# Starting attention inside the query projection of a two-layer decoder trunk

## The edit

The first two units' scores are issued after the third query piece, and the next two after the fourth. Each query piece is squared, summed and scaled by itself, the last two between units. The hidden layer of the compressed blocks now takes the blocks as weights (60 columns, keys and values side by side) and the 256 hidden channels as moving data; its result is turned by TensorE after GELU. GELU moves behind unit 4, the turned copies behind unit 6, the norm of the block keys to units 8 and 9, and the scores over blocks from unit 2 to unit 10 (`CMP_AT`). The value products of the blocks no longer begin each unit's accumulation; they close a group of eight units (`block_values`). The splits of `mixB` 0, 1 and 2 go behind units 2, 3 and 15. The position rows are made before job 2 of the feed-forward network instead of after it. The diff, cut:

```diff
     for j in range(FFN // 256):
+        if j == BIAS_AT:
+            job(("biasw",), 2 * (j % 2))
...
             return b, JBASE[b] + k + i * JPER[b]
 
...
+        CMP_AT = [10 + HB // 2 * ORDER.index(tt) for tt in range(TT)]
         units = [(tt, h) for tt in ORDER for h in range(HB)]
+        SPLIT_AT = (2, 3, 15)
 
         def pv_release(eng, u):
 
-            if u % 8 == 7:
-                filled(eng, ("OT", u // 8))
-            else:
-                eng.wait_ge(pv_done, u - u // 8 + 1)
+            eng.wait_ge(pv_done, u + 1)
 
...
-            add_squares(2)
             pool.wait_ge(rows_out, 16)
             pool.dma_start(BD, bass.AP(scratch, P - 1, [[HB * row - 1, P], [row, HB], [1, T]])).then_inc(bias_in, 16)
+            add_squares(2)
 
             pool.memset(KCZ, 0.0).then_inc(keys_zero, 1)
+            pool.wait_ge(keys_zero, 1)
+            pool.wait_ge(squares_added, 2)
+            pool.memset(GB, 0.0).then_inc(hid_zero, 1)
+            pool.wait_ge(hid_zero, 1)
...
+            def query_squares(b):
+
                 evacuated(act, ("qB", b))
                 if b >= 2:
                     act.wait_ge(keys_scaled, b - 1)
                 act.activation(qsq[:, 2 * b:2 * b + 2, :], QT[:, 2 * b:2 * b + 2, :], ACT.Square).then_inc(query_squared, 1)
-                if b == 0:
-                    refill(make_hi, act, ("qB", 0))
...
+            def query_factors(b):
+
                 k = filled(act, ("qsum", b))
...
+                v = qsq[:, 2 * b:2 * b + 2, :]
+                act.activation(v, ps[:, k, :].rearrange("p (c t) -> p c t", c=2), ACT.Ln, bias=eps[:, :], scale=1.0 / DH).then_inc(bank_free[k], 1)
                 evacuated(act, ("qsum", b))
-                v = qsq[:, 2 * b:2 * b + 2, :]
                 act.activation(v, v, ACT.Exp, scale=-0.5).then_inc(rs_b, 1)
...
-            for b in (1, 2, 3):
-                refill(make_hi, act, ("qB", b))
-            act.preload_act_table_set("gelu_apprx_tanh_and_others")
-            for s in range(2):
-                k = filled(act, ("hid", s))
...
+            def blocks_gelu():
+
+                act.preload_act_table_set("gelu_apprx_tanh_and_others")
+                act.wait_ge(hid_zero, 1)
+                k = filled(act, ("hid",))
+                act.activation(GB[0:G * NCMP], ps[0:G * NCMP, k, 0:HID], ACT.Gelu_apprx_tanh).then_inc(gelu_done, 1)
+                act.activation(GB[64:BOTH], ps[64:BOTH, k, 0:HID], ACT.Gelu_apprx_tanh).then_inc(bank_free[k], 1)
+                act.preload_act_table_set("natural_log_exp_and_others")
+
+            def blocks_spread():
+
+                k = filled(act, ("hidT",))
+                turned_hid = ps[:, k, 0:2 * P].rearrange("p (m n) -> p m n", m=2)
+                act.activation(GH[:, :, :], turned_hid[:, :, 0:G * NCMP], ACT.Copy).then_inc(gelu_done, 1)
+                for m in range(2):
+                    blocks = turned_hid[:, m, 64:BOTH].rearrange("p (g n) -> p g n", g=G)
+                    last = act.activation(GHV[:, m, :].rearrange("p (g h n) -> p g h n", g=G, h=HP),
+                                          blocks.unsqueeze(2).to_broadcast([P, G, HP, NCMP]), ACT.Copy)
                 last.then_inc(bank_free[k], 1)
-            act.preload_act_table_set("natural_log_exp_and_others")
-            k = filled(act, ("kc",))
-            act.activation(kcsq, ps[:, k, 0:G * NCMP], ACT.Square).then_inc(sq_b, 1)
-            act.activation(KCT, ps[:, k, 0:G * NCMP], ACT.Copy).then_inc(bank_free[k], 1)
+
+            def block_keys():
+
+                k = filled(act, ("kc",))
...
+            query_squares(0)
+            refill(make_hi, act, ("qB", 0))
+            query_squares(1)
+            query_factors(0)
+            query_squares(2)
+            query_factors(1)
             for s in range(len(units) + LAG):
                 if s < len(units):
                     w = P * (units[s][0] + 1)
...
+                if s == 1:
+                    query_squares(3)
+                    query_factors(2)
+                if s == 2:
+                    query_factors(3)
+                if s == 4:
+                    blocks_gelu()
+                if s == 6:
+                    blocks_spread()
+                if s == 7:
+                    block_keys()
+                if s == 8:
                     k = filled(act, ("kcsum",))
                     act.activation(kcsq, ps[:, k, 0:G * NCMP], ACT.Ln, bias=eps[:, :], scale=1.0 / DH).then_inc(bank_free[k], 1)
                     evacuated(act, ("kcsum",))
                     act.activation(kcsq, kcsq, ACT.Exp, scale=-0.5).then_inc(rs_b, 1)
+                if s in SPLIT_AT:
+                    refill(make_hi, act, ("qB", 1 + SPLIT_AT.index(s)))
...
+                if j == BIAS_AT:
+                    k = filled(dve, ("biasw",))
+                    dve.tensor_copy(biasrow, ps[0:HB, k, :]).then_inc(bank_free[k], 1)
...
-            k = filled(dve, ("biasw",))
-            dve.tensor_copy(biasrow, ps[0:HB, k, :]).then_inc(bank_free[k], 1)
...
+            def query_normed(b):
+
+                dve.wait_ge(rs_b, b + 3)
+                evacuated(dve, ("qB", b))
+                v = slice(2 * b, 2 * b + 2)
+                dve.scalar_tensor_tensor(QT[:, v, :], QT[:, v, :], cols[:, ROW_Q:ROW_Q + 1], qsq[:, v, :], ALU.mult, ALU.mult).then_inc(norm_b, 1)
...
-                query_scaled(s + 1)
-            query_scaled(3)
...
+            query_scaled(1)
+            query_normed(0)
+            query_scaled(2)
+            query_normed(1)
...
-            for n in range(3):
-                refill(make_lo, dve, ("qB", n + 1))
-                biased(n)
...
-                if s == 1:
+                if s == 9:
...
-                if s == 4:
+                if s == 8:
...
                     last.then_inc(bank_free[k], 1)
-                if 2 < s < len(units):
+                if s < len(units):
                     biased(s)
+                if s == 1:
+                    query_scaled(3)
+                if s == 2:
+                    query_normed(3)
                 if s in CMP_AT:
                     cmp_scores(CMP_AT.index(s))
...
+                if s == 1:
+                    query_normed(2)
+                if s in SPLIT_AT:
+                    refill(make_lo, dve, ("qB", 1 + SPLIT_AT.index(s)))
             pv_release(dve, len(units) - 3)
             input_lo(OT)
...
+                if j == BIAS_AT:
+                    pe.wait_ge(onehot_loaded, 16)
+                    b = free_bank(pe, ("biasw",))
+                    mm(ps[0:HB, b, :], tb[:, :], OH[:, 0:2 * T], True, True).then_inc(bank_full[b], 1)
...
             last.then_inc(bank_full[b], 1)
-            dense("qB")
-            for n in range(4):
+
+            def query_sum(n):
+
                 pe.wait_ge(query_squared, n + 1)
                 b = free_bank(pe, ("qsum", n))
                 mm(ps[:, b, :], halves, qsq[:, 2 * n:2 * n + 2, :], True, True).then_inc(bank_full[b], 1)
+
...
                     free_bank(pe, ("OT", u // 8))
-                evacuated(pe, ("PCT", tt))
-                evacuated(pe, ("vc",))
                 out_at = P * (h // 2 % 4)
-                mm(ps[:, b, out_at:out_at + P], VCZ[:, h // 2, :], PCT[:, tt, h // 8, :], True, False, skip_group_check=True)
                 for n in range(2):
...
-                                      PTB[:, (u + n) % 4, at:at + P], False, final, skip_group_check=True)
+                                      PTB[:, (u + n) % 4, at:at + P], u % 8 == 0 and br == 0 and s == 0, False, skip_group_check=True)
                             if final:
-                                last.then_inc(bank_full[b] if (u + n) % 8 == 7 else pv_done, 1)
-
-            for s in range(2):
-                pe.wait_ge(rc_ready, G * (s + 1))
-                b = free_bank(pe, ("hid", s))
-                for half in range(2):
-                    w = raw_arrived(pe, ("w1", 2 * s + half)).rearrange("p (k n) -> p k n", n=HID)
+                                last.then_inc(pv_done, 1)
...
+            def block_values(n):
+
+                tt, first = units[8 * n]
+                b = J[("OT", n)][0]
+                evacuated(pe, ("PCT", tt))
+                evacuated(pe, ("vc",))
+                for j in range(4):
+                    last = mm(ps[:, b, P * j:P * j + P], VCZ[:, first // 2 + j, :], PCT[:, tt, first // 8, :], False, True, skip_group_check=True)
+                last.then_inc(bank_full[b], 1)
+
+            project(("qB", 0), True)
+            project(("qB", 1), False)
+            query_sum(0)
+            project(("qB", 2), False)
+            query_sum(1)
+            pe.wait_ge(keys_copied, 16 * 4)
+            scores(0)
+            project(("qB", 3), False)
+            query_sum(2)
+            scores(2)
+            query_sum(3)
+            pe.wait_ge(rc_ready, 2 * G)
+            b = free_bank(pe, ("hid",))
+            for half in range(2):
```

(128 more changed lines are left out.)

## What the kernel has to compute

```python
q = rmsnorm(h @ w_q, q_gain) * 64 ** -0.5            # 16 heads of 64, 4 key groups
k_cmp = rmsnorm(gelu(blocks(k0) @ w1_k) @ w2_k, gk)  # 15 blocks of 32 tokens, stride 16
v_cmp = gelu(blocks(v0) @ w1_v) @ w2_v
pc = masked_softmax(q @ k_cmp.T + bias(dist_c), dist_c >= 0)
ps = masked_softmax(q @ k_slc.T + bias(dist), causal)   # 256 tokens: all blocks are selected
pw = masked_softmax(q @ k_win.T + bias(dist), causal)
o = g0 * (pc @ v_cmp) + g1 * (ps @ v_slc) + g2 * (pw @ v_win)
h = h + o @ w_out
h = h + sum over the top 2 of 8 experts of weight * swiglu(rmsnorm(h))   # 3584 hidden channels
```

## Baseline

| | before |
|---|---|
| median of 3 runs | 1443.01 us (1440.4 to 1443.49) |
| profiled execution, its own time | 1440.81 us |
| span of the profile | 1439.2 us |
| TensorE busy (matmuls) | 1380.9 us, 96% |
| VectorE busy | 433.9 us, 30% |
| ScalarE busy | 307.4 us, 21% |
| granted TensorE clock, mean | 0.984 |

### Its profile

One profiled execution on the slowest core, in us unless ns is written; L12 is line 12 of the kernel. 1 busy time (PEld: TensorE's weight loads), 2 busy tenths in 40 slices (PEclk: granted clock), 3 DMA queues, 4 the chain that ended last, 5 costly groups with the idle time before them and its releaser, 6 DMA issues.

```text
span 1439.2 us, 36218 instructions
## 1 busy us (share of the span) xinstructions
PE 1380.9 (96%) x16208; PEld 831.3 (58%) x16208; DVE 433.9 (30%) x646; ACT 307.4 (21%) x495; POOL 144.5 (10%) x215
## 2 busy tenths in 40 slices
PE   7999999999997799999999999999999999999995
PEld 7999999998895583343343343343343343344343
DVE  5985555555567730110110110110110110110120
ACT  5744543434545821000000000000000000000000
POOL 0600100001203705001001001001001001001001
PEclk9999999999997998999999999999999999999998
DMA  9853465557986056999999999999999999999993
GB/s 280 261 168 118 152 202 176 177 189 166 215 242 240 1 206 252 402 418 402 419 418 400 419 418 401 419 418 402 418 418 401 418 419 402 419 418 390 419 399 143
DMA packets 132786, 454.83 MB, mean 316 GB/s; under 512 B 12452, under 2 KB 74109, under 8 KB 132643
## 3 DMA queue, kind: packets, MB, share of 16 engines
q1 hardware_dynamic: 126386, 435.11, 78.0%
q0 software_dynamic: 6080, 17.37, 5.2%
q10 hardware_dynamic: 176, 0.14, 0.0%
HBM read 436.46 MB, written 14.55 MB: 313 GB/s over the span
## 4 chain that ended last, share of the span: by engine, by line
PE 86%; DMA 8%; DVE 3%; ACT 2%; issue 1%; POOL 0%; SPq 0%; POOLq 0%; ACTq 0%; DVEq 0%
PE ps L1647 85%; DMA more<-in_moe_w_gu 4%; DMA ring<-in_moe_w_down 3%; ACT x_hi L926 1%; DMA ring<-in_a_w_in 1%; DVE arena L1492 1%; DVE arena L1489 1%; DMA arena<-item_rows,arena 0%; ACT arena L1134 0%; PE ps L1951 0%; ACT x_hi L956 0%; DVE arena L1493 0%; ACT between L1155 0%; POOL arena L788 0%; PE ps L1759 0%
## 5 line engine op out<-in xcount | busy, mean ns | idle before, releaser
L1647 PE MATMUL ps<-more,arena 128*32 128x448 f32 x3456 | 330.0, 539 | 4.7 <-DMA more<-in_moe_w_gu 4.7
L1616 DVE TENSOR_TENSOR arena<-arena,ps 128x448 f32<-128x448 f32 x48 | 29.8, 621 | 769.6 <-PE ps L1647 765.4
L1647 PE MATMUL ps<-ring,arena 128*32 128x448 f32 x2688 | 258.7, 542 | 1.2 <-ACT arena L1201 1.2
L1647 PEld LDWEIGHTS ps<-more,arena 128*32 128x32 f32 x3456 | 105.1, 110 | 225.4 <-issue 212.1
L1647 PE MATMUL ps<-ring,between 128*32 128x256 f32 x3360 | 189.6, 379 | 0.5 <-DMA ring<-in_moe_w_down 0.4
L1647 PEld LDWEIGHTS ps<-ring,arena 128*32 128x32 f32 x2688 | 82.2, 110 | 168.3 <-issue 158.2
L522 DVE TENSOR_TENSOR w_lo<-ring,w_hi 128x2048 fp32r<-128x2048 f32 x67 | 153.5, 2294 | 77.8 <-ACT w_hi L516 77.7
L1647 PEld LDWEIGHTS ps<-ring,between 128*32 128x32 f32 x3360 | 105.2, 110 | 86.9 <-issue 7.8
L516 ACT ACTIVATE w_hi<-ring 128x2048 fp32r<-128x2048 f32 x67 | 127.6, 1910 | 97.5 <-PE ps L1647 87.9
L1647 PE MATMUL ps<-more,between 128*32 128x256 f32 x2016 | 115.3, 379 | 0.0
L1212 ACT ACTIVATE arena<-ps 128x448 f32<-128x448 f32 x48 | 26.1, 543 | 414.2 <-PE ps L1647 414.2
(11 more groups left out here) (269 smaller groups left out, 1137.0 us busy)
## 6 DMA issues: line engine op xcount, KB each, us to landing
more<-in_moe_w_gu SPq DMA_DIRECT2D x144, 896.0 KB, 20.0
ring<-in_moe_w_gu SPq DMA_DIRECT2D x112, 896.0 KB, 19.5
ring<-in_moe_w_down SPq DMA_DIRECT2D x80, 896.0 KB, 20.0
more<-in_moe_w_down SPq DMA_DIRECT2D x48, 896.0 KB, 20.2
ring<-in_ffn_w_gu SPq DMA_DIRECT2D x22, 1024.0 KB, 5.1
ring<-in_a_w_in SPq DMA_DIRECT2D x16, 1024.0 KB, 11.6
ring<-in_ffn_w_down SPq DMA_DIRECT2D x11, 1024.0 KB, 5.0
ring<-in_w_kv SPq DMA_DIRECT2D x6, 1024.0 KB, 4.9
```

The source lines that it names most:

```text
L1616: dve.tensor_tensor(SU[:, a, :], SU[:, a, :], ps[:, b, 0:QUARTER], ALU.mult).then_inc(bank_free[b], 1)
L1647: return pe.matmul(o, w, x, start=start, stop=stop, **kw)
```

## Timing with the edit

Change in run time: +0.72%.

The changed kernel takes 1452.84 us (1451.83 to 1456.05) against 1442.16 us for the kernel before: ratio 1.0072, interval 1.0058 to 1.0087. It is slower by some 10.4 us, 16 us above the forecast of 1437 and 10 us above the top of its range.

A forecast was written before the change was run, and what follows sets the result against it. Attention was taken as bound by a loop through three engines, VectorE first, with a fill ahead. 11 us earlier start less 2.3 and 4 leaves near 5, perhaps 1 more from the clock: 1437 us, range 1430 to 1443.

The forecast's parts named there:

- The start of the units: In attention, unit 0's bias addition near 416 us and unit 4's near 439, each 11 us earlier than before.
- the sum that took that lead as gain: In attention, 11 us of earlier start less 2.3 for a split and 4 for the blocks' work leaves near 5.
- The branch: Blocks' scores, keys and values, done before unit 5 until now, give back about 4 us on VectorE, an estimate.
- The split behind unit 15: In the attention loop, a weight split placed behind unit 15 gives back 2.29 us.
- The position rows only change place: Position rows, made at another point of the kernel, only move; no cost was put on them.
- The hidden layer: Hidden layer of the compressed blocks, on TensorE: should need about half its 14.5 us.
- The slower way: In attention, TensorE waits for GELU and turned blocks, clock stays low, 7 us eats the 5: 1445 us; slower 0.12.

## Review

### Why the prediction was wrong

The prediction was 1437 us, a gain of 5; the kernel became 10.4 us slower. The main cause: the earlier start of the units saved next to nothing, because it only pulled them ahead of work that had stood before them (with the compressed branch left out of both kernels, the lead of 9.8 us at unit 4 turns into a lag of 1.2 us), and three prices came on top: the position rows (3.6 us), the third weight split inside the units (3 to 5 us) and the compressed branch inside the units (3.6 us more than where it stood). By the timed runs they sum to 3.6 + 4.9 + 3.6 = 12.1 us, against 10.4 measured; by the start of the experts in the traces to 4.6 + 3.1 + 2.2 = 9.9 us, against 9.65. So what the start gave back, taken as the remainder, is 0 to 2 us. By the intervals of the timed runs each of the three prices is uncertain by some 3 us, so how they divide rests on the traces, one execution of each kernel. With the rows and the third split put back, and the block chain issued later, the kernel still took 1445.11 us, 0.27% more than before, so the prices do not add up exactly.

- **The start of the units was right, and read as the wrong thing.** Unit 0 was put near 416 us and unit 4 near 439; they start at 418.28 and 440.36, 8.7 and 9.8 us earlier than before, and with the position rows back in their old place at 415.10 and 437.19. The step that failed is the sum that took that lead as gain: 11 us, less 2.3 for a split and 4 for the branch, near 5. The kernel before had by unit 4 already done GELU, the second layer and the block keys; the changed kernel had not. With the compressed branch left out of both, unit 4 begins at 440.67 us in the changed kernel and at 439.44 in the old one. So the lead at unit 4 is the branch, put off. Without the 3 us that the rows had cost by then, some 2 us of lead would be real, and the split behind unit 15 takes more than that.
- **The branch was priced at about 4 us of VectorE's work.** VectorE's own operations for it, up to unit 5 of the kernel before, do take 4.9 us; the step failed in counting them alone. Leaving the branch out saved 13.0 us in the changed kernel and 9.4 in the old one. In the loop it holds up three engines in turn: ScalarE's two table loads and GELU run from 443.11 to 446.49, TensorE waits 2.92 us until GELU is done and another 1.57 and 0.77 for copies that ScalarE makes behind the second load, then gives unit 8's scores only at 454.70, and VectorE starts unit 8 at 456.56. The lead falls from 10.2 us at unit 6 to 2.5 at unit 8; by the kernel without the branch, 5.2 us of its cost lie there, 4.7 between units 8 and 15, and 3.5 between units 16 and 31, where the second tile's block scores now stand. Issuing the second layer behind unit 8's scores brought that unit forward by 3.2 us and left unit 15 where it was, at 475.61 us against 474.98, so the order in TensorE's queue alone is not the reason.
- **The split behind unit 15 was priced at 2.29 us, VectorE's half.** Units 15 and 16 begin 6.78 us apart against 2.49 before. VectorE waits 2.70 us until ScalarE's half of 1.89 us is done and then takes 2.29, and unit 16's bias addition stands behind both. With that split after the loop they begin 2.53 us apart, and the kernel took 1447.08 us, 4.9 us less, and its experts began 3.1 us earlier. Ahead of the loop in the kernel before, ScalarE worked at the second piece (to 425.24 us) while VectorE did the first (from 423.54).
- **"The position rows only change place" was wrong.** Made before job 2 of the network, they share PSUM bank 0 with that job's gate product by the program, and VectorE copies them out only behind its splits, at 187.21 us. TensorE stands 4.02 us until that copy is done, and its next two passes take 3.78 and 2.87 us, where a pass at full clock takes 2.08. With the rows alone back in their old place the kernel took 1447.82 us, 3.6 us less. The Trainium skill, "PSUM — Partial Sum Buffer", section "Engine vs sequencer instructions", says that the queues of ScalarE, VectorE and GpSimd are strictly first in, first out; by that rule the copy could not pass the splits, and the trace agrees: it starts at 187.21, as the split of 2.29 us begun at 185.00 ends.
- **The hidden layer came out nearly as expected**: about half of 14.5 us was forecast, and it takes 8.72 us. Much of that is lost again, as TensorE waits 3.77 us ahead of it, 12.5 us in all: by the program it uses the bank of the last query sum, which ScalarE empties behind unit 2's exponential, from 428.21 to 428.88 us, and the first product starts at 428.98.
- **The slower way was named, with a price from the wrong place.** TensorE does wait for GELU, and the clock of the stretch from 440.6 to 474 us is low, 0.74 against 0.79 before. But the 1445 us of that forecast came from the clock (27% more on 27.07 us of TensorE's work), and TensorE is busy 25.02 us there, not longer than before; the rows and half of the split were left out.

What stays open: how much the two splits behind units 2 and 3 cost by themselves (units 2, 3 and 4 start 8.0 and 6.8 us apart), and how much of the branch's 13.0 us falls on the low clock; neither was tried alone. With the branch left out of the changed kernel the clock from 440.6 to 474 us is 0.90 instead of 0.74, so the two go together, but no run here tells them apart.

### What to carry to other kernels

A lead read at one point of a loop is a gain only if the same work has been done by then in both versions: strike the moved work out of both, and see what is left of the lead. Work that two engines do one after the other can cost the sum of both halves when it is put between steps of a loop that alternates between the same two engines; here that was 4.25 us, 1.9 on one engine and 2.3 on the other. When a small product borrows a bank, the next product in that bank waits for all that stands ahead of the copy in the queue of the engine that empties it, so look at that queue and not at the copy's own time (0.67 us here, for a wait of 4.02).

### What was not expected of the hardware

A wait of 4.02 us in the middle of dense work cost more than itself: the granted clock of 175 to 200 us was 0.86 where it had been 1.00. While the pass after the wait ran, from 187.94 to 191.50 us, it was 0.50, the lower of TensorE's two levels (1.2 instead of 2.4 GHz), and that pass took 3.78 us against 2.08; the next, at a mean of 0.66, took 2.87. The two passes lost 2.5 us by that. In the same stretch with the rows put back the clock is 1.00 and TensorE is busy all 25 us.
